# The last query projection of an attention, half of it moved in among the attention's first units

### What is the reference?

```python
q = rmsnorm(dq.reshape(b, n, DIFF_HEADS, 2, DIFF_DH).transpose(0, 2, 1, 3, 4), q_norm_g)
qd = apply_axial_rope(qd, cos, sin)
od = diff_attend(qd, k_all, v_all, lam)   # 4 heads, 512 queries, 768 keys
# in one block of 128 queries:
s = jnp.einsum('bhqcd,bhkcd->bhcqk', qb, k_all).astype(jnp.float32) * (DIFF_DH ** -0.5)
p = jax.nn.softmax(s, axis=-1)
a = (p[:, :, 0] - lam.astype(jnp.float32) * p[:, :, 1]).astype(v_all.dtype)
o = jnp.einsum('bhqk,bhkd->bqhd', a, v_all)
```

### Which lines change?

Query 3's projection no longer runs as one block. Its first four steps stand before the attention, between the sums of other norms, two steps behind unit 0's scores and two behind unit 1's. ScalarE copies its result from PSUM into Qd in its step 1 and squares it there; the sum of squares is made at TensorE's step 3 (it was step 1) in bank 7 (it was 6), the root at ScalarE's step 3 (was 2), VectorE's three steps at 4, 6 and 7 (were 3, 4 and 5), GpSimd's rotation at 7 (was 5).

```diff
-        DQS = (3, 3, 6, 6)
+        DQS = (3, 3, 6, 7)
 # ScalarE
             out_root(2)
             out_root(3)
-            query_square(3)
...
-                if n == 2:
+                if n == 1:
+
+                    used(("dq", 3, 0))
+                    e.activation(Qd[:, 3, :], bank(DQ[3]), ACT.Copy).then_inc(s.lq, 1)
+                    w.wait_ge(s.lq, 1)
+                    w.wait_ge(s.p_sum, job["dq2"])
+                    e.activation(tmp[0][:, :], Qd[:, 3, :], ACT.Square).then_inc(s.hnq, 1)
+                if n == 3:
                     query_root(3)
 # VectorE
-                e.scalar_tensor_tensor(tmp[2][:, :], bank(DQ[i]), v("diff_q_norm_g"), r, ALU.mult, ALU.mult).then_inc(s.hnt, 1)
+                e.scalar_tensor_tensor(tmp[2][:, :], bank(DQ[i]) if i < 3 else Qd[:, 3, :], v("diff_q_norm_g"), r, ALU.mult, ALU.mult).then_inc(s.hnt, 1)
...
-                if n in (3, 4, 5):
-                    last_query(n - 3)
+                if n in (4, 6, 7):
+                    last_query((4, 6, 7).index(n))
 # GpSimd
-                if n == 5:
+                if n == 7:
                     rotated(4 + 3, Qd[:, 3, :])
 # TensorE
-            for i in range(4):
+            for i in range(3):
...
-                if i == 3:
-                    between[5] = lambda: sums("h2", s.hosq, 3, ones, tmp[1], HS[2])
                 gemm([("dq", i, 0)], [(bank(DQ[i]),) + x_part], x_ready, between=between)
                 freed[DQ[i]] = [(s.hnt, 4 + i + 1)]
+
+            def last_query(k):
+                b = DQ[3]
+                wh, wl = unit(J["dq", 3, 0])
+                if k == 0:
+                    fill(b)
+                e.matmul(bank(b), wh[:, k, :], hxh[:, k, :], start=(k == 0), stop=False)
+                e.matmul(bank(b), wh[:, k, :], hxl[:, k, :], start=False, stop=False)
+                mm = e.matmul(bank(b), wl[:, k, :], hxh[:, k, :], start=False, stop=(k == 7))
+                if k == 7:
+                    mm.then_inc(s.used, 1)
+                    freed[b] = [(s.lq, 1)]
+
+            last_query(0)
+            last_query(1)
+            query_sums(2)
+            last_query(2)
+            sums("h2", s.hosq, 3, ones, tmp[1], HS[2])
+            last_query(3)
             sums("h3", s.hosq, 4, ones, tmp[1], HS[3])
 
 
             for n in range(21):
-                if n == 1:
+                if n == 3:
                     query_sums(3)
...
+                if n < 2:
+                    last_query(4 + 2 * n)
+                    last_query(5 + 2 * n)
```

More of the change, by code:

```diff
@@ L154 @@
     "kds", "kde", "kdm", "kt", "ktk", "up", "stv", "qis", "qie", "qin",
-    "hnq", "hnt", "hnc", "hns", "hng", "hnv", "hno",
+    "hnq", "hnt", "hnc", "hns", "hng", "hnv", "hno", "lq",
     "lsub", "lexp", "lmul", "lp", "lat", "hop", "hosq", "hov", "mg", "rsilu",
```

### What does the profiler show before the change?

How to read it: one execution, slowest core, us unless ns; L and a number is a source line. 1 busy time by engine, 2 the same in 40 slices (tenths; PEclk the granted TensorE clock), 3 DMA queues, 4 the chain that set the end, 5 groups by cost and what they waited for, 6 DMA issues and landing times.

```text
span 1621.2 us, 19638 instructions
## 1 busy us (share of the span) xinstructions
PE 1567.1 (97%) x7839; PEld 1250.1 (77%) x7839; DVE 932.6 (58%) x1409; ACT 734.9 (45%) x1158; POOL 125.8 (8%) x89
## 2 busy tenths in 40 slices
PE   8998999898999999999999899999989999999998
PEld 3676876677788888888878677788778788888887
DVE  5666777875844433334555555365756776257745
ACT  4453545675432222223443766555556544234432
POOL 0000213640000000000010011130010000000000
PEclk9999999799999999999999999999999999999999
DMA  9541111103434233222232222143313232333221
GB/s 384 198 154 49 43 53 65 52 2 122 145 136 138 76 110 105 96 83 88 98 102 66 68 72 79 39 144 91 91 42 99 69 107 73 106 117 91 88 79 68
DMA packets 49262, 157.67 MB, mean 97 GB/s; under 512 B 5618, under 2 KB 12402, under 8 KB 48660
## 3 DMA queue, kind: packets, MB, share of 16 engines
q1 hardware_dynamic: 47632, 151.74, 28.5%
q10 hardware_dynamic: 1540, 4.69, 0.8%
HBM read 154.31 MB, written 2.10 MB: 96 GB/s over the span
## 4 chain that ended last, share of the span: by engine, by line
PE 79%; DVE 11%; ACT 8%; issue 2%; DMA 1%; POOL 0%; ACTq 0%; DVEq 0%; SPq 0%
PE pall L2276 18%; PE pall L2278 18%; PE pall L2277 18%; PE pall L2766 2%; PE pall L2351 2%; PE pall L2768 2%; PE pall L2767 2%; DVE wlo L1324 1%; PE pall L2310 1%; PE pall L2312 1%; PE pall L2311 1%; ACT whi L588 1%; ACT e L890 1%; DVE R L1337 1%; DVE statd L1671 1%
## 5 line engine op out<-in xcount | busy, mean ns | idle before, releaser
L1324 DVE TENSOR_TENSOR wlo<-raw,whi 128x1024 fp32r<-128x1024 f32 (+2 forms) x261 | 290.7, 1115 | 304.5 <-ACT whi L588 304.4
L588 ACT ACTIVATE whi<-raw 128x1024 fp32r<-128x1024 f32 (+2 forms) x263 | 247.2, 942 | 192.9 <-PE pall L2278 173.9
L2276 PE MATMUL pall<-h5h,whi 128*128 128x512 f32 x320 | 125.4, 392 | 2.5 <-DVE wlo L1324 2.5
L2278 PE MATMUL pall<-h5h,wlo 128*128 128x512 f32 x320 | 125.2, 391 | 0.0
L2277 PE MATMUL pall<-h5l,whi 128*128 128x512 f32 x320 | 125.0, 391 | 0.0
L2276 PE MATMUL pall<-h2h,whi 128*128 128x512 f32 x320 | 124.5, 389 | 0.0
L2277 PE MATMUL pall<-h2l,whi 128*128 128x512 f32 x320 | 124.5, 389 | 0.0
L2278 PE MATMUL pall<-h2h,wlo 128*128 128x512 f32 x320 | 124.5, 389 | 0.0
L2276 PEld LDWEIGHTS pall<-h5h,whi 128*128 128x128 f32 x320 | 60.5, 189 | 15.4 <-issue 2.9
L2277 PEld LDWEIGHTS pall<-h5l,whi 128*128 128x128 f32 x320 | 60.5, 189 | 12.7
L2278 PEld LDWEIGHTS pall<-h5h,wlo 128*128 128x128 f32 x320 | 60.4, 189 | 12.5
(11 more groups left out here) (491 smaller groups left out, 3713.1 us busy)
## 6 DMA issues: line engine op xcount, KB each, us to landing
raw<-in_weights SPq DMA_DIRECT2D x204, 512.0 KB, 3.5
mraw<-in_wmod SPq DMA_DIRECT2D x32, 512.0 KB, 4.9
mod<-in_weights SPq DMA_DIRECT2D x16, 512.0 KB, 15.3
raw<-in_weights SPq DMA_DIRECT2D x25, 256.0 KB, 2.6
raw<-in_weights SPq DMA_DIRECT2D x32, 192.0 KB, 2.3
xT<-in_x SPq DMA_DIRECT2D x1, 2048.0 KB, 13.1
xT<-in_x ACTq DMA_DIRECT2D x1, 2048.0 KB, 8.1
out_y<-xT SPq DMA_DIRECT2D x5, 256.0 KB, 2.3
```

Source lines behind the costliest of these rows:

```text
L588: e.activation(whi[j % 3][:, 0:cols(j)], raw[j % 4][:, 0:cols(j)], ACT.Copy).then_inc(s.hi, 1)
L1324: e.tensor_tensor(wlo[j % 3][:, 0:n], raw[j % 4][:, 0:n], f(whi[j % 3][:, 0:n]), ALU.subtract).then_inc(s.lo_v, 1)
L2276: e.matmul(o_, a[:, kk, :], xh(k), start=(k == 0), stop=False)
L2278: mm = e.matmul(o_, b[:, kk, :], xh(k), start=False, stop=(k == nk - 1))
```

### What were the times without the change?

| | before |
|---|---|
| time, median of 3 runs | 1623.83 us (1623.71 to 1628.09) |
| profiled execution: time / span | 1623.01 us / 1621.2 us |
| TensorE busy | 1567.1 us (97%) |
| VectorE busy | 932.6 us (58%) |
| ScalarE busy | 734.9 us (45%) |
| GpSimd busy | 125.8 us (8%) |
| chain that ended last | PE 79%, DVE 11%, ACT 8%, issue 2%, DMA 1% |
| granted TensorE clock, whole run | 0.99 |

### What was predicted before the run?

Where the change acts, not TensorE but VectorE's work through the last output norm was taken as the bound. Minus 0.4, plus 1, minus 1.3, about minus 0.7, plus half a microsecond gained for the clock, gave 1622.6 us, range 1618.5 to 1626.0.

### What happened to the run time?

Run time stayed within half a per cent, down by 0.24%.

| | before | changed |
|---|---|---|
| time, median of 18 runs each | 1623.55 us (1620.57 to 1628.26) | 1620.42 us (1615.71 to 1624.21) |
| ratio, 95% interval | | 0.9976 [0.9967, 0.9985] |
| profiled execution: time / span | 1623.01 / 1621.2 us | 1619.12 / 1617.3 us |

The changed kernel is 2.4 to 5.4 us faster, about 3.9 us by the ratio. Its trace answers the rows of before as follows. First the timeline of VectorE and ScalarE, as in the earlier trace rows (start us, us, engine, line, operation, tiles, idle before and releaser).

What follows compares the result with a forecast made beforehand.

Steps and rivals of the forecast that it cites:

- TensorE's 2.7 us ahead of the attention: Twelve matmuls taken out ahead of the attention free 2.7 us of TensorE time, which mostly turn into waiting.
- the earlier sum of the third query: Ahead of the attention, this sum comes 0.69 us earlier, of which ScalarE can use some 0.4 us.
- six matmuls at half clock between units 1 and 2: Between these units' scores, six moved matmuls cost about 2.8 us at half clock, of which 1 us is felt.
- ScalarE's copy and square: Before unit 2's exponential, the new copy and square, some 1.2 us, fit beside ScalarE's 1.48 us of idling.
- moving the norm's root from unit 2 to unit 3: On ScalarE, the root of about 2 us moves to where ScalarE idles nearly as long; counted as 1.3 us gained.
- Half a microsecond for a clock kept or brought back sooner in the first units: In the attention's first units, added dense matmuls may keep TensorE's clock or restore it sooner, gaining half a microsecond.
- The sum, minus 0.7 and then minus 1.2 us: Whole kernel: minus 0.4, plus 1, minus 1.3, about minus 0.7 us; then half a microsecond more gained for the clock.

### Why was the prediction right in direction and range, and where it was wrong?

The main cause, as far as the runs tell, is one part of the change that the prediction did not price: VectorE's third step of query 3's norm (shuffle, product with the sine) and GpSimd's rotation left unit 5 of the attention for unit 7, and with them went an idle time of TensorE behind which its clock can fall. With the whole projection ahead of the attention, the norm's root and first two steps where they were before and only these two late, the kernel took 1619.52 us, ratio 0.9964 [0.9953, 0.9976] to the kernel before; with them early too, 1623.24 us, ratio 0.9985 [0.9971, 0.9999]. The two intervals still share 0.9971 to 0.9976. All six kernels run with the third step late, the changed one among them, lie between 0.9964 and 0.9979. Of the others, the kernel before with only its sums earlier gave 0.9996, and the one with all steps early 0.9985, but 0.9975 once TensorE's idle time was filled. No run puts these two alone back into the changed kernel.

How it costs: in unit 5 VectorE did shuffle, product and then a key part (a subtraction of 128x768 that gives the low part of a head's keys), which took 2.03 us beside GpSimd's rotation and 0.95 us without it. Unit 6's maxima came after that, its exponentials later still, and TensorE idled 1.82 us before unit 7's scores. Moving the third step and the rotation away makes unit 6's exponential earlier by about 2.4 us; 1.67 us of it remained from unit 5 to unit 8 in the kernel where they alone were late. In the changed kernel's profiled execution 0.76 us remained: unit 6, which now holds the second step, gave 1.29 us back, against 0.33 us where only the third step is late. By unit 5 that execution was already 3.11 us ahead; there the clock was back sooner and the first transposes were copied 2.45 us earlier. So it is not this trace that points to the third step as the main part, but the medians of the kernels that leave out one part each. The Trainium skill, in "SBUF — State Buffer", section "SBUF: two separate sides", says that VectorE and GpSimd share a pair of ports as an exclusive lock, held for a whole instruction by whichever starts first, among others between a VectorE operation with two SBUF inputs and a GpSimd operation that reads SBUF. The trace agrees: the key part began at 319.59 during a GpSimd product that ended at 320.80, and ended at 321.62, 0.82 us after it.

The idle time has a second price that falls only in some executions: behind it the granted clock dropped to 0.50. With the norm's steps early it was 0.50 from 324 to 328 and 3.15 us went in one unit; with six idle matmuls put into that gap it stayed at 1.00, nothing went, and the median was 1620.75 us, ratio 0.9975 [0.9967, 0.9984], although TensorE did more. In the profiled execution of the kernel before there was the gap but not the drop. That the gain came with the third step early, once the gap was filled, speaks for the clock as the larger part. How the 3.9 us divide between the wait and the clock stays open, since the intervals overlap. The Trainium skill, in "TensorE: Matmul & The Clock Gate", section "Why this matters for your kernels", warns of idle gaps between bursts of matmuls because the clock falls back after them. Its warning is of longer gaps than the 1.81 us behind which the clock fell here, and the measurement decides; behind 1.82 us at the same place, in the kernel before, it did not fall.

The steps of the prediction, one by one:

- That TensorE's 2.7 us ahead of the attention mostly turn into waiting: right. Unit 1's scores still waited for VectorE's last output norm, and with the whole projection put back before the attention the ratio was the same, 0.9976 [0.9968, 0.9985].
- That the earlier sum of the third query gives 0.4 us: right in size, 0.42 us in the trace. Alone it gave a ratio of 0.9996 [0.9984, 1.0007].
- That six matmuls at half clock between units 1 and 2 cost 1 us: mis-sized. They did run at half clock, and VectorE idled 0.80 us for unit 2's scores behind them; but its key part had ended sooner, at 298.16 instead of 299.60, and unit 2's exponential came 0.54 us earlier than before, against 0.46 us with the whole projection ahead. On balance they cost nothing.
- That ScalarE's copy and square fit into its idle time before unit 2's exponential: right, it arrived there without idling.
- That moving the norm's root from unit 2 to unit 3 gains 1.3 us: not to be seen in the time. With the root put back the kernel took 1621.37 us, ratio 0.9979 [0.997, 0.9987], against 0.9976 [0.9967, 0.9985] as changed, some 0.5 us inside the noise. In the trace the place did matter: with the root back, unit 3's exponential came 1.06 us later than in the changed kernel, TensorE idled 1.75 us ahead of unit 1's transposes and the granted clock fell to 0.53 behind that.
- Half a microsecond for a clock kept or brought back sooner in the first units: the clock was back at full by 300 instead of 313 and the units around it came earlier, but with the sum of squares at unit 1, where half clock lasted to about 308, the ratio was 0.9969 [0.9955, 0.9983], and with only the third step and the rotation late, where it lasted to about 311, 0.9964 [0.9953, 0.9976]. It isn't what the gain rests on.
- The sum, minus 0.7 and then minus 1.2 us: too small against the measured 3.9 us, because the third step's move out of unit 5 was missing from it: the prediction gave that move no term and did not ask what stood behind it in VectorE's list. That the time lay in the range is in part luck: the 1 us counted as a loss and the 1.3 us counted as a gain nearly cancel, and the times show neither, while the largest part was not in the sum.

### What carries over to other kernels?

When a change moves a chain of small steps later, price the place that each step leaves, not only the place that it goes to: on an engine that works through its list in order, whatever stood behind it moves up. Look first at the unit in which several side jobs meet, above all a VectorE operation with two inputs in SBUF beside GpSimd work. And a bubble of under 2 us on TensorE can cost more than its length, because the clock may fall behind it; a few idle matmuls in the bubble are a cheap way to find out.

### What did the runs show of the hardware?

The clock fell behind some of TensorE's idle times and not behind others of the same length: behind 1.81 us in the attention with the norm's steps at their old places, not behind 1.82 us at the same place in the kernel before; behind 1.75 us ahead of unit 1's transposes with the norm's root at its old place; behind 2.50 us near 1289 in the kernel before, not behind 2.48 us in the changed one. The runs of one kernel spread with it: the changed kernel's 18 runs reported mean granted clocks of 0.991 to 0.997 and times of 1624.21 to 1615.71 us, the longest at the lowest clock. Twelve matmuls more on a TensorE that shows 97% busy cost nothing (0.9969 [0.9956, 0.9981]): where an engine fills its waits, its busy share doesn't say that it is the bound.
